# Another order of rows for the weight transfers of the feed-forward and down stages

### What does this kernel compute?

```python
    x = x + rmsnorm(mix, norm_mix_post[l])          # mix = concat[u, y] @ w_out
    h = rmsnorm(x, norm_ffn_pre[l])                 # 2048 channels
    f = (jax.nn.silu(h @ w_gate[l]) * (h @ w_up[l])) @ w_down[l]   # 5632 hidden channels
    x = x + rmsnorm(f, norm_ffn_post[l])
```

### What does the change do?

Wide units of the feed-forward and down stages (not of the output projection) are still read by two transfers to the even and the odd partitions, but the first now reads rows 0 to 63 and the second rows 64 to 127, and within a transfer the rows are taken in the order 0, 16, 32, 48, 1, 17, ... (`"(r e) c -> e r c"` with e = 16). Row 64q + 16r + e thus lands in partition 2(4e + r) + q. So that channels match, the columns of `h_row` and `hidden` are written in that order (two operations in place of one), and the gains `ffn_g` are loaded once more in that order by two transfers of 64 rows of 64 bytes. The last 128 hidden channels of each column group, whose weights are no wide units, keep their order.

```diff
+DEALT = 2
+PD = P // DEALT
+ENGINES = 16
+ER = PD // ENGINES
...
-                lap[slot] += 1
+                if wide and n >= AT_FFN[0]:
+                    lap[slot] += 1
+                    transfers.append((n, slice(q, P, DEALT), slice(q * PD, (q + 1) * PD), slot, 16 * lap[slot]))
+                else:
+                    lap[slot] += 1
+                    rows = slice(q, P, 2) if wide else slice(0, P)
+                    transfers.append((n, rows, rows, slot, 16 * lap[slot]))
                 parts.append((slot, 16 * lap[slot]))
-                transfers.append((n, slice(q, P, 2) if wide else slice(0, P), *parts[-1]))
...
+        def source(n, rows):
+
+            src = stream[n][0][rows, :]
+            if stream[n][1] <= STEP or n < AT_FFN[0]:
+                return src
+            return src.rearrange("(r e) c -> e r c", e=ENGINES)
...
-                sp.dma_start(ring[rows, at:at + size], src[rows, :]).then_inc(part_loaded[slot], 16)
+                sp.dma_start(ring[rows, at:at + size], source(n, src_rows)).then_inc(part_loaded[slot], 16)
...
+            for i in range(DEALT):
+                act.dma_start(ffn_g[slice(i, P, DEALT), :],
+                              params[i * PD:(i + 1) * PD, PAT["ffn_g"]:PAT["ffn_g"] + KC]
+                              .rearrange("(r e) c -> e r c", e=ENGINES)).then_inc(ffn_g_loaded, 16)
...
+            def blocks(rows, q):
+
+                return rows.rearrange("p (b q r e) -> p b q r e", q=DEALT, r=ER, e=ENGINES)[:, :, q]
+
+            def dealt(rows, q):
+
+                return rows.rearrange("p (b e r q) -> p b q r e", q=DEALT, r=ER, e=ENGINES)[:, :, q]
...
-            dve.tensor_scalar(h_row[:, :], x_res[:, :], inv, None, ALU.mult).then_inc(h_scaled, 1)
+            for q in range(DEALT):
+                dve.tensor_scalar(dealt(h_row[:, :], q), blocks(x_res[:, :], q), inv, None, ALU.mult).then_inc(h_scaled, 1)
             dve.wait_ge(h_turned, 1)
+            dve.wait_ge(ffn_g_loaded, 16 * DEALT)
...
-                dve.tensor_tensor(hidden[:, i % 2, 0:width], ps[:, pass_banks(i)[1], 0:width], silu_gate[:, i % 2, 0:width],
-                                  ALU.mult).then_inc(hid_made, 1)
+                whole = width - P if i == len(PASSES) - 1 else width
+                for q in range(DEALT):
+                    dve.tensor_tensor(dealt(hidden[:, i % 2, 0:whole], q), blocks(ps[:, pass_banks(i)[1], 0:whole], q),
+                                      blocks(silu_gate[:, i % 2, 0:whole], q), ALU.mult).then_inc(hid_made, 1)
+                if whole < width:
+                    dve.tensor_tensor(hidden[:, i % 2, whole:width], ps[:, pass_banks(i)[1], whole:width],
+                                      silu_gate[:, i % 2, whole:width], ALU.mult).then_inc(hid_made, 1)
```

More of the change, by code:

```diff
@@ L159, in build @@
         skip = keep("skip", [P, HEADS, OWN])
+        ffn_g = keep("ffn_g", [P, KC])
         stat = keep("stat", [P, 36])
@@ L200, in build @@
         own_made, own_taken = sem("own_made"), sem("own_taken")
+        ffn_g_loaded = sem("ffn_g_loaded")
         post_loaded, post_spread, post_taken, stored = (sem("post_loaded"), sem("post_spread"), sem("post_taken"),
@@ L316, in _ @@
             sp.dma_start(dt_cols[:, :, :], w_dt).then_inc(dtw_loaded, 16)
-            for t, (n, rows, slot, landed) in enumerate(transfers):
+            for t, (n, rows, src_rows, slot, landed) in enumerate(transfers):
                 src, size = stream[n]
@@ L320, in _ @@
                 if t >= FLIGHT:
-                    _, _, earlier_slot, earlier_landed = transfers[must_have_landed(t)]
+                    _, _, _, earlier_slot, earlier_landed = transfers[must_have_landed(t)]
                     sp.wait_ge(part_loaded[earlier_slot], earlier_landed)
@@ L517, in _ @@
                 if i >= 2:
-                    act.wait_ge(hid_made, i - 1)
+                    act.wait_ge(hid_made, DEALT * (i - 1))
                 act.activation(silu_gate[:, i % 2, 0:width], ps[:, pass_banks(i)[0], 0:width], ACT.Silu).then_inc(gate_silu, 1)
@@ L727, in _ @@
             inv = inverse(1)
-            dve.tensor_scalar(h_row[:, :], x_res[:, :], inv, None, ALU.mult).then_inc(h_scaled, 1)
+            for q in range(DEALT):
+                dve.tensor_scalar(dealt(h_row[:, :], q), blocks(x_res[:, :], q), inv, None, ALU.mult).then_inc(h_scaled, 1)
             dve.wait_ge(h_turned, 1)
+            dve.wait_ge(ffn_g_loaded, 16 * DEALT)
             dve.tensor_tensor(h_t[:, :, :].rearrange("p (j c) t -> p c j t", j=TILES),
                               ps[:, HT_BANK, :].rearrange("p (c j t) -> p c j t", j=TILES, t=OWN),
-                              pcol("ffn_g", 0, KC).rearrange("p (j c) -> p c j", j=TILES).unsqueeze(3)
+                              ffn_g[:, :].rearrange("p (j c) -> p c j", j=TILES).unsqueeze(3)
                               .to_broadcast([P, KC // TILES, TILES, OWN]), ALU.mult).then_inc(h_ready, 1)
@@ L982, in _ @@
             join_sums(1)
-            pe.wait_ge(h_scaled, 1)
+            pe.wait_ge(h_scaled, DEALT)
             for b in range(RW // P):
@@ L993, in hid_turn @@
                 _, width = PASSES[i]
-                pe.wait_ge(hid_made, i + 1)
+                pe.wait_ge(hid_made, DEALT * (i + 1) + (i == len(PASSES) - 1))
                 if i >= 2:
@@ L1003, in _ @@
                 if i >= 2:
-                    pe.wait_ge(hid_made, i - 1)
+                    pe.wait_ge(hid_made, DEALT * (i - 1))
                 for n in range(KC // ku):
```

### Where does the old version spend its time?

The page is one execution under the profiler, slowest core; times in us unless marked ns, Lnnn a source line. Parts: engine busy times, 40 slices in busy tenths (PEclk is TensorE's granted clock), DMA queues, the critical chain, the costliest instruction groups (busy, mean ns, idle before and its releaser), DMA issues.

```text
span 599.3 us, 5697 instructions; the slowest of 8 cores (596.4 to 599.3 us)
## 1 busy us (share of the span) xinstructions
PE 363.9 (61%) x2553; PEld 183.1 (31%) x2553; DVE 65.5 (11%) x124; ACT 53.6 (9%) x108; POOL 6.1 (1%) x26
## 2 busy tenths in 40 slices
PE   2999999999965534454355434446456443553346
PEld 2867568487621101111011101112112222221123
DVE  2241010377300100000000000000000000000001
ACT  3242010221420200000000000000000100000000
POOL 3000000000000000000000000000000000000000
PEclk9999999999977776776767776786776677677768
DMA  8999999999999999999999999999999999999994
GB/s 236 339 325 332 337 334 339 340 336 355 338 343 342 346 346 344 324 352 349 337 350 343 338 348 337 336 344 349 344 341 346 344 348 347 328 344 336 348 315 182
DMA packets 10431, 200.22 MB, mean 334 GB/s; under 512 B 1700, under 2 KB 1956, under 8 KB 2344
## 3 DMA queue, kind: packets, MB, share of 16 engines
q1 hardware_dynamic: 10256, 199.63, 97.8%
q10 hardware_dynamic: 152, 0.24, 0.2%
HBM read 199.60 MB, written 0.26 MB: 333 GB/s over the span
## 4 chain that ended last, share of the span: by engine, by line
DMA 78%; PE 21%; DVE 0%; ACT 0%; issue 0%; DVEq 0%; SPq 0%; ACTq 0%
DMA ring<-in_w_ffn 45%; DMA ring<-in_w_down 20%; PE ps L833 12%; DMA ring<-in_w_out 8%; PE ps L811 5%; DMA ring<-in_w_last 2%; PE ps L775 2%; DMA x_rows<-in_x_win 1%; PE ps L821 1%; DMA ring<-in_w_end 1%; PE ps L785 0%; PE ps L887 0%; DVE xs_t L533 0%; ACT x_t L398 0%; PE ps L848 0%
## 5 line engine op out<-in xcount | busy, mean ns | idle before, releaser
L1011 PE MATMUL ps<-ring,h_t 128*32 128x512 f32 (+1 forms) x768 | 128.7, 837 | 134.0 <-DMA ring<-in_w_ffn 134.0
L1011 PEld LDWEIGHTS ps<-ring,h_t 128*32 128x32 f32 x768 | 35.0, 155 | 225.8 <-issue 224.5
L943 PE MATMUL ps<-ring,hid_t 128*32 128x256 f32 x704 | 61.7, 522 | 67.2 <-DMA ring<-in_w_down 65.3
L833 PE MATMUL ps<-x_t,ring 128*128 128x256 f32 x384 | 84.6, 380 | 0.0
L833 PEld LDWEIGHTS ps<-x_t,ring 128*128 128x128 f32 x384 | 72.6, 190 | 12.5 <-issue 2.9
L943 PEld LDWEIGHTS ps<-ring,hid_t 128*32 128x32 f32 x704 | 31.2, 148 | 97.3 <-issue 89.8
L740 DVE TENSOR_TENSOR hidden<-ps,silu_gate 128x512 f32<-128x512 f32 (+1 forms) x3 | 1.9, 648 | 261.9 <-PE ps L1011 261.9
L811 PE MATMUL ps<-ring,x_t 128*64 128x512 f32 x128 | 28.3, 595 | 0.0
L519 ACT ACTIVATE silu_gate<-ps 128x512 f32<-128x512 f32 (+1 forms) x3 | 1.7, 561 | 240.6 <-PE ps L1011 240.6
L943 PE MATMUL ps<-ring,y_t 128*32 128x512 f32 x64 | 11.0, 850 | 13.2 <-DMA ring<-in_w_out 13.2
L775 PE MATMUL ps<-turn_by,x_rows 128*128 128x128 f32 x64 | 10.1, 336 | 11.0 <-DVE turn_by L543 11.0
(11 more groups left out here) (157 smaller groups left out, 140.2 us busy)
## 6 DMA issues: line engine op xcount, KB each, us to landing
ring<-in_w_ffn SPq DMA_DIRECT2D x32, 2048.0 KB, 24.6
ring<-in_w_down SPq DMA_DIRECT2D x20, 2048.0 KB, 24.5
ring<-in_w_ffn SPq DMA_DIRECT2D x16, 1536.0 KB, 18.2
ring<-in_w_glu SPq DMA_DIRECT2D x8, 2048.0 KB, 19.3
ring<-in_w_out SPq DMA_DIRECT2D x8, 2048.0 KB, 24.4
ring<-in_w_blocks SPq DMA_DIRECT2D x6, 2048.0 KB, 18.8
ring<-in_w_z SPq DMA_DIRECT2D x4, 2048.0 KB, 18.7
ring<-in_w_c SPq DMA_DIRECT2D x2, 2048.0 KB, 18.8
```

Source lines behind the costliest of these rows:

```text
L833: last = pe.matmul(ps[:, block_bank(m), 0:WIN], w[:, b, k, :], x_t[:, k, :], start=(k == 0), stop=(k == KC - 1))
L943: last = pe.matmul(tile(bank, j)[:, 0:width], chunk, w[:, i, j, b, :], start=(first and i == 0), stop=(final and i == len(chunks) - 1))
L1011: last = pe.matmul(tile(pass_banks(i)[g], j)[:, 0:width], h_t[:, k, :], w[:, g, j, :], start=(k == 0), stop=(k == KC - 1))
```

### How long did it take before?

| | |
|---|---|
| time, median of 3 runs (lowest to highest) | 601.27 us (600.54 to 601.78) |
| time of the profiled execution | 601.05 us |
| span of its slowest core, core 4 | 599.3 us |
| busy share of TensorE, VectorE, ScalarE | 61%, 11%, 9% |
| read from device memory by the core | 199.60 MB, 333 GB/s over the span |
| chain that ended last, shares of DMA and TensorE | 78%, 21% |
| wide 2 MB transfers: from issue to landing (feed-forward, down, output) | 24.6, 24.5, 24.4 us |

### Did it help?

New time over old: 1.3596, so slower.

| | before | after |
|---|---|---|
| time, median of 8 runs each, same chip | 600.4 us (599.89 to 601.78) | 823.39 us (811.08 to 835.43) |
| span of the slowest core in the profile | 599.3 us | 818.6 us |

The ratio is 1.3596 (95% interval 1.3533 to 1.3658): the change makes the kernel 36% slower.

The account below looks back on a forecast made before the run. The prediction took the rate of the weight transfers to bound the kernel from 136 us on. About 3 us less from 345 in place of 342 GB/s, perhaps 0.5 us more in pass 3, gave 598 us, range 590 to 606.

Parts of the forecast that it names:

- only the rate of the weight transfers could move the time: From 136 us to the end: the kernel waits for weights, 25.00 us per feed-forward pair of 4 MB units, 24.25 down.
- the on-chip extras are hidden: Feed-forward stage: two strided products replace one of 648 ns while TensorE waits anyway; early gain loads below 0.5 us.
- the partitions they land in ... stay as they are; what changes is which addresses are read at the same moment: Weight transfers: bytes, number, partitions and row length stay; only the addresses read at the same moment change.
- The forecast gain of 3 us: 52 transfers of 2 MB, 109 MB: 319 us at 342 GB/s, 316 at 345, so about 3 us less.
- 0.5 us more: Pass 3 of the feed-forward stage: may itself gain this much beyond the 3 us.
- The chance of 0.30 for slower: Whole kernel: chance 0.30 of slower by over 0.2%, beside 0.50 for faster and 0.20 for within 0.2%.

### Why was the prediction wrong?

**The main cause.** The change rewrites the source of each wide transfer as 16 by 4 rows (`"(r e) c -> e r c"`), against 64 destination partitions. That form alone, put on the kernel before with its rows left in their places but for a gap behind every four, took 818.8 us where the kernel before took 595.9 us; the change as a whole took 823.39 against 600.4 us. The feed-forward and down stages fell from 342 GB/s to 221 on the slowest core, and on a single core without company from 430 to 215: to one half, with sixteen rows under way at a time in both and each 32 KB row taking 2.48 us in place of 1.21 (medians). Sending the lower and upper 64 partitions separately, with plain source rows, gave about the same slow rate (211 to 214 GB/s on the slowest core, 843.04 us), although those source rows, written to every second partition, took 608.48 us. So the partitions written can by themselves cost as much as the form does; that the form costs its time in the same way was not shown.

How the form leads to the slow rate is open: no record tells which engine read which row or wrote which partition. The 214 to 216 GB/s of the one core alone, the 221 of the slowest of eight cores, the 217 to 218 of the form alone and the 211 to 214 of the lower and upper halves agree within 5%; that they have one cause is the author's estimate from this agreement.

**Step by step.**

- That only the rate of the weight transfers could move the time held: 215 us of the 219 us by which the span grew are 134.2 MB at 221 in place of 342 GB/s.
- That the on-chip extras are hidden held: the run that kept all of them and only read the rows of each half in the order in which they lie took 1.0042 times the kernel before (1.0027 to 1.0058), so they and the contiguous halves together cost 0.4%, and at most about 0.6%.
- The step that failed is "the partitions they land in ... stay as they are; what changes is which addresses are read at the same moment". The partitions as a set did stay. But the form of the access was left out of the working, and it decided the time: with the rows nearly in their old places the 16 by 4 form alone read 217 to 218 GB/s, as slow as the change.
- The forecast gain of 3 us takes pass 3's 345 GB/s for the 32 KB rows in place of their 342. No run shows 345 GB/s for the new order: it read 221 to 222, and pass 3, which was to gain 0.5 us more, read 221. In the kernel before, 343 to 347 in pass 3 against 342 to 345 in passes 1 and 2 over the eight cores is hardly a difference. Where the rows lay moved little in any run without the 16 by 4 form: 337 GB/s with each half read in the order of its rows (the kernel took 1.0042 times the kernel before), 343 to 345 with even and odd rows in pieces of 16 KB.
- The chance of 0.30 for slower had the sign of the result, but the range ended at 606 us, and the time grew by 223 us.

**What stays open.** Whether the new order of the rows would gain or lose anything by itself was not measured, since the form that reads them in that order brings the slow rate along. Why some cores climb to 314 GB/s in the middle of a stage and others stay at 221 to the end was not shown. Two readings belong to it. With lower and upper 64 partitions all eight cores read 212 to 217 GB/s from 200 to 450 us, and the fastest of them no more than 238 from 460 to 576. And the lone core read 214 to 220 GB/s in five stretches of 90 to 140 us from 200 to 760 us.

### What carries over to other kernels?

Rewriting only the source access of a transfer can cost its rate: here 16 by 4 rows to every second partition read 221 to 222 GB/s on the slowest core, and 64 by 1 rows of the same halves to the same partitions 337 to 341. Try the same outermost count for source and destination first, and check the GB/s of the stage, since the DMA busy share stayed at 1.00 while the rate fell from 342 to 221 GB/s. One core alone shows the loss most clearly: its rate fell to 0.50 (430 to 215 GB/s), with all cores to 0.65. Splitting a unit into even and odd partitions is not the same as splitting it into lower and upper halves: here the second cost 41%.

### What did the runs show of the hardware that was not expected?

One core alone reads 430 GB/s in the feed-forward stage of the kernel before, against 342 to 345 on each of eight, so the kernel takes 500.0 us in place of about 600. In the 16 by 4 form the slowest of eight cores reads no less (221) than one alone (215). And the slow rate isn't stable: in the changed kernel the cores of one execution ended between 685.2 and 818.6 us with the same program and equal bytes.
